# Small work of a projection job in three parts instead of one, in a hybrid attention decoder step

**Profiler page.** How to read it: one execution, slowest core, us unless ns; L and a number is a source line. 1 busy time by engine, 2 the same in 40 slices (tenths; PEclk the granted TensorE clock), 3 DMA queues, 4 the chain that set the end, 5 groups by cost and what they waited for, 6 DMA issues and landing times.

```text
span 609.6 us, 12243 instructions
## 1 busy us (share of the span) xinstructions
PE 579.4 (95%) x4534; PEld 472.8 (78%) x4534; DVE 401.9 (66%) x927; ACT 278.2 (46%) x605; POOL 151.5 (25%) x196
## 2 busy tenths in 40 slices
PE   3999999999999999999999999999999999999995
PEld 1488676776685987776775768998999999998784
DVE  0355015978879654887875764888766686857863
ACT  6233235232312425765756654354735454543443
POOL 1216450360350346544554430000000000000130
PEclk9889999999899989999999999999999999999999
DMA  9982632322432454100400305422434316085003
GB/s 313 384 309 57 252 124 78 101 80 69 147 100 74 138 141 130 47 2 11 129 3 28 114 1 139 139 85 55 138 70 131 78 40 169 1 285 173 1 28 120
DMA packets 52427, 68.37 MB, mean 112 GB/s; under 512 B 5089, under 2 KB 34969, under 8 KB 52208
## 3 DMA queue, kind: packets, MB, share of 16 engines
q1 hardware_dynamic: 49744, 56.85, 30.7%
q10 hardware_dynamic: 1808, 6.31, 2.9%
q0 software_dynamic: 816, 4.43, 1.8%
HBM read 62.99 MB, written 6.66 MB: 114 GB/s over the span
## 4 chain that ended last, share of the span: by engine, by line
PE 70%; DVE 19%; ACT 4%; issue 3%; DMA 1%; POOL 1%; SPq 0%; DVEq 0%; ACTq 0%; POOLq 0%
PE psum L1026 8%; PE psum L1244 8%; PE psum L1028 7%; PE psum L1027 7%; PE psum L1305 6%; PE psum L1567 5%; PE psum L1535 5%; PE psum L1490 5%; PE psum L1405 3%; PE psum L1052 2%; PE psum L1160 2%; DVE tab L2439 2%; DVE w_lo L2120 1%; DVE w_lo L2124 1%; PE psum L1041 1%
## 5 line engine op out<-in xcount | busy, mean ns | idle before, releaser
L1026 PE MATMUL psum<-w_hi,hT_hi 128*128 128x512 f32 (+3 forms) x192 | 70.7, 368 | 0.7 <-DVE rope_b L2177 0.4
L936 POOL TENSOR_TENSOR w_lo<-stage,w_hi 128x1024 fp32r<-128x1024 f32 (+2 forms) x22 | 44.2, 2011 | 108.9 <-ACT w_hi L1714 108.9
L1714 ACT ACTIVATE w_hi<-stage 128x1024 fp32r<-128x1024 f32 (+2 forms) x38 | 37.0, 974 | 71.9 <-PE psum L1028 39.8
L1028 PE MATMUL psum<-w_lo,hT_hi 128*128 128x512 f32 (+3 forms) x192 | 67.8, 353 | 0.0
L1027 PE MATMUL psum<-w_hi,hT_lo 128*128 128x512 f32 (+3 forms) x192 | 67.7, 353 | 0.0
L1017 POOL TENSOR_TENSOR y<-y,final_g 128x512 f32<-128x512 f32 (+1 forms) x5 | 7.8, 1582 | 211.0 <-ACT merged L2007 211.0
L1887 ACT ACTIVATE prob<-psum,softmax_stats 128x384 f32<-128x384 f32 (+2 forms) x96 | 49.3, 527 | 7.8 <-DVE softmax_stats L2316 7.7
L1026 PEld LDWEIGHTS psum<-w_hi,hT_hi 128*128 128x128 f32 x192 | 37.8, 197 | 10.8 <-issue 3.1
L997 POOL TENSOR_SCALAR prob<-prob,softmax_stats,gates 128x384 f32<-128x384 f32 (+2 forms) x64 | 38.5, 616 | 24.3 <-DVE softmax_stats L2363 24.3
L2316 DVE CUSTOM_DVE_ANT_0 psum<-psum,tab 128x128 f32<-128x128 f32 (+5 forms) x78 | 34.4, 488 | 11.7 <-PE psum L1490 8.0
L1028 PEld LDWEIGHTS psum<-w_lo,hT_hi 128*128 128x128 f32 x192 | 37.6, 196 | 4.5
(11 more groups left out here) (387 smaller groups left out, 1533.5 us busy)
## 6 DMA issues: line engine op xcount, KB each, us to landing
stage<-in_w_in SPq DMA_DIRECT2D x10, 1024.0 KB, 5.7
stage<-in_w_ada SPq DMA_DIRECT2D x8, 1024.0 KB, 10.2
stage<-in_w_in SPq DMA_DIRECT2D x10, 512.0 KB, 5.4
tab<-in_w_in SPq DMA_DIRECT2D x4, 1024.0 KB, 5.6
staging<-in_x_prompt ACTq DMA_DIRECT2D x4, 512.0 KB, 6.2
cached<-in_cache_nsa_kv SPq DMA_DIRECT2D x32, 64.0 KB, 2.3
stage<-in_cache_nsa_kv SPq DMA_DIRECT2D x16, 128.0 KB, 2.1
stage<-in_state_nsa_win_kv SPq DMA_DIRECT2D x2, 1024.0 KB, 6.4
```

The source lines that it names most:

```text
L936: last = pool.tensor_tensor(dst, src, hi.bitcast(F32), ALU.subtract)
L1026: mm(out, left[0], right[0], start=first, stop=False, skip_group_check=True)
L1028: return mm(out, left[0], right[1], start=False, stop=last, skip_group_check=True)
L1714: last = A(dst, src, ACT.Copy)
```

**Timings so far.**

| | us |
|---|---|
| median of 3 runs | 609.41 |
| lowest and highest run | 607.63, 610.99 |
| span of the profiled execution | 609.6 |
| TensorE matmul busy in it | 579.4 (95%) |
| VectorE busy | 401.9 (66%) |
| ScalarE busy | 278.2 (46%) |
| GpSimd busy | 151.5 (25%) |
| share of the chain of waits: TensorE, VectorE, ScalarE | 70%, 19%, 4% |

**Task.**

```python
h, gate_ada = ada_norm(x, c, norm_g, w_ada, b_ada)        # silu(c) @ w_ada + b_ada gives shift, scale, gate
nq, nkv, ng, nz, dq, dkv, iq, ik, iw, dz, mg = jnp.split(h @ w_in, cuts, axis=-1)
...
def compress(rows, pe, w1, w2):                            # blocks of 32 rows, stride 16
    blk = rows[:, blk_idx] + pe[None, None, :, None, :]
    flat = jnp.swapaxes(blk, 2, 3).reshape(Bx, n_cmp, G, CMP_BLOCK * HEAD_DIM)
    return jax.nn.silu(flat @ w1) @ w2
ck = compress(nsa_all[:, :, 0], cmp_pe[0], cmp_w1[0], cmp_w2[0])
cv = compress(nsa_all[:, :, 1], cmp_pe[1], cmp_w1[1], cmp_w2[1])
...
dots = jnp.einsum('bthd,bsd->bths', idx_q, idx_k) * (IDX_DIM ** -0.5)
score = jnp.einsum('bths,bth->bts', jax.nn.relu(dots), idx_w) * (IDX_HEADS ** -0.5)
score = jnp.where(causal[None], score, NEG)
_, sel = lax.top_k(score, topk)                            # 128 of 512 for the prompt, 65 of 260 for the samples
```

**Change tried.** The list of small work of each job is cut in three parts; part 0 stands behind the job's first piece, part 1 behind the second, part 2 behind the third. ScalarE splits weights between the parts. A few entries change places: the dots of tile 1 go from job 2 to job 1, "ck" from job 3 to job 4, "cvp" and "cvs" from job 4 to job 5. The top-k rounds are given by a table, so many behind each part, and the selection for the samples stands in job 4, behind part 2. The loads of "cmp_w1" come behind both halves of a job's weights, and the cached values are gathered ahead of the weights of job 4.

```diff
@@ -97,45 +97,39 @@


 def _plan_aux():
     aux = []

-    def add(at, kind, n, e):
-        aux.append((at, kind, n, e))
-
-    def queries(at, which, pairs):
-        for j in pairs:
-            add(at, "q", (which, j), "av"[j % 2])
-
-    for kind, n, e in (("mod", (4, 0), "a"), ("qi", 0, "a"), ("modT", (4, 0), "v"), ("qi", 1, "v"), ("ki", 0, "a"),
-                       ("si", 0, "v")):
-        add(1, kind, n, e)
-    for kind, n, e in (("cmpT", 0, "v"), ("cmpT", 1, "a"), ("k", SLC, "a"), ("kn", SLC, "v"), ("ikT", 0, "a"),
-                       ("ikT", 1, "v"), ("ikT", 2, "a"), ("ikT", 3, "v")):
-        add(2, kind, n, e)
-    for t in (1, 2, 3):
-        for h in range(4):
-            add(2, "dots", (t, h), "a")
-            if (t, h) == (1, 1):
-                add(2, "sdots", 0, "a")
-    add(2, "ssum", 0, "v")
-    queries(3, PLAIN, range(4))
-    add(3, "qs", PLAIN, "v")
-    queries(3, ROT, range(2))
-    for n in range(4):
-        add(3, "raw", (0, n), "av"[n % 2])
-    queries(3, ROT, range(2, 4))
-    for kind, n, e in (("qs", ROT, "v"), ("hid", 0, "a"), ("mod", (4, 1), "a"), ("ck", 0, "v"), ("modT", (4, 1), "v")):
-        add(3, kind, n, e)
-    queries(4, DSAQ, range(2))
-    for n in range(4):
-        add(4, "raw", (1, n), "av"[n % 2])
-    queries(4, DSAQ, range(2, 4))
-    for kind, n, e in (("qs", DSAQ, "v"), ("hid", 1, "a"), ("mod", (5, 0), "a"), ("cvp", 0, "v"), ("cvs", 0, "a"),
-                       ("cvs", 1, "v"), ("modT", (5, 0), "v")):
-        add(4, kind, n, e)
-    for kind, n, e in (("mod", (5, 1), "a"), ("selx", 0, "a"), ("selx", 1, "a"), ("modT", (5, 1), "v"),
-                       ("grow", 0, "v"), ("grow", 1, "v"), ("k", WIN, "a"), ("kn", WIN, "v")):
-        add(5, kind, n, e)
+    def add(job, part, *works):
+        aux.extend(((job, part), kind, n, e) for kind, n, e in works)
+    def queries(which, pairs):
+        return [("q", (which, j), "av"[j % 2]) for j in pairs]
+    def raws(which):
+        return [("raw", (which, n), "av"[n % 2]) for n in range(4)]
+    def dots(*tiles):
+        return [("dots", (t, h), "a") for t in tiles for h in range(4)]
+    add(1, 0, ("mod", (4, 0), "a"))
+    add(1, 1, ("qi", 0, "a"), ("qi", 1, "v"), ("ki", 0, "a"), ("si", 0, "v"))
+    add(1, 2, ("modT", (4, 0), "v"), *dots(1))
+    add(2, 0, ("ikT", 0, "a"), ("ikT", 1, "v"), ("ikT", 2, "a"), ("ikT", 3, "v"), ("sdots", 0, "a"))
+    add(2, 1, ("ssum", 0, "v"), ("cmpT", 0, "v"), ("cmpT", 1, "a"), ("k", SLC, "a"), ("kn", SLC, "v"), *dots(2))
+    add(2, 2, *dots(3))
+    add(3, 0, ("mod", (4, 1), "a"), *queries(PLAIN, range(4)), ("qs", PLAIN, "v"))
+    raw, q = raws(0), queries(ROT, range(4))
+    add(3, 1, ("modT", (4, 1), "v"), q[0], raw[1], raw[0], q[1], raw[2], raw[3])
+    add(3, 2, q[2], q[3], ("qs", ROT, "v"), ("hid", 0, "a"))
+    raw, q = raws(1), queries(DSAQ, range(4))
+    add(4, 0, ("mod", (5, 0), "a"), ("ck", 0, "v"), q[0], q[1])
+    add(4, 1, ("modT", (5, 0), "v"), q[2], raw[1], raw[0], q[3], raw[2], raw[3])
+    add(4, 2, ("qs", DSAQ, "v"), ("hid", 1, "a"))
+    add(5, 0, ("selx", 0, "a"), ("selx", 1, "a"), ("cvp", 0, "v"), ("cvs", 0, "a"), ("cvs", 1, "v"))
+    add(5, 1, ("mod", (5, 1), "a"), ("grow", 0, "v"), ("grow", 1, "v"))
+    add(5, 2, ("modT", (5, 1), "v"), ("k", WIN, "a"), ("kn", WIN, "v"))
     return aux


@@ -226,10 +220,10 @@
         LOADS.extend(("ada", c, h) for h in range(2))
         if c >= 2:
             LOADS.append(("w", 0, e))
-    for job, extra in ((1, [("ada", 4, 0)]), (2, []),
-                       (3, [("cmpw", 0, 0), ("ada", 4, 1)]),
-                       (4, [("cmpw", 1, 0), ("ada", 5, 0)]), (5, [("ada", 5, 1)])):
-        LOADS.extend([("w", job, 0), *extra, ("w", job, 1)])
+    for job, first, second in ((1, [("ada", 4, 0)], []), (2, [], []),
+                               (3, [("ada", 4, 1)], [("cmpw", 0, 0)]),
+                               (4, [("ada", 5, 0)], [("cmpw", 1, 0)]), (5, [("ada", 5, 1)], [])):
+        LOADS.extend([("w", job, 0), *first, ("w", job, 1), *second])
     LOADS.append(("w", 6, 0))
     LOADS.extend(("kv", b, T) for b, T in KV_ORDER)
     LOADS.append(("w", 6, 1))
@@ -261,7 +255,7 @@
 H_ORDER = [0, 1, 2, 3, 4, 5, KT, 6, 7]


-CACHED_BEFORE = [("w", 1, 1), ("w", 3, 0), ("cmpw", 1, 0)]
+CACHED_BEFORE = [("w", 1, 1), ("w", 3, 0), ("w", 4, 0)]


 def slot(i):
@@ -586,7 +580,7 @@
             eng.wait_ge(aux_act if e == "a" else aux_dve, sum(x[3] == e for x in AUX[:i + 1]))

         def aux_last_read(job):
-            return sum(x[0] <= job + 1 for x in AUX)
+            return sum(x[0][0] <= job + 1 for x in AUX)

         def job_pieces(job):
             return range(FIRST[job], FIRST[job + 1])
@@ -1187,8 +1181,8 @@
                         if final and t < 3:
                             last.then_inc(t_done if job < G0 else g_done, 1)
                     last.then_inc(piece_used, 1)
-                    if q == 0 and job < G0:
-                        aux(job)
+                    if q < 3 and job < G0:
+                        aux(job, q)
                     if JOBS[job] == ("y", 0) and q in (1, 2):
                         residual_gate(q - 1)

@@ -1318,7 +1312,7 @@
                     last = pe.transpose(out[0:m, P * t:P * t + P], pick(t), ident)
                 return last

-            def aux(slot):
+            def aux(*slot):
                 for i, (at, kind, n, _) in enumerate(AUX):
                     if at != slot:
                         continue
@@ -1824,8 +1818,8 @@
                     moves(kind, n, src, lambda o, x: A(o, x, ACT.Copy)).then_inc(*tell(aux_act))

             for job in range(G0):
-                aux(job)
-                for n in before_evac(job):
+                for third, n in enumerate(before_evac(job)):
+                    aux(job, third)
                     split_hi(n)
                 read_tiles(job)
                 for n in after_evac(job):
@@ -2212,11 +2206,6 @@
                         else:
                             tt(dst, dst, part_t, ALU.add).then_inc(*tell(aux_dve))
                         continue
-                    if kind == "ck":
-                        rounds(2, 8)
-                    elif kind == "cvp":
-                        rounds(2, 4)
-                        rounds(3, 4)
                     dve.wait_ge(aux_done, i + 1)
                     if kind == "ssum":
                         tt(scoreS[:, :], src[0:NS, 0:NKS], tb("midx", NS), ALU.add).then_inc(*tell(aux_dve))
@@ -2240,6 +2229,7 @@
                 link(dve.match_replace(out=row, in_to_replace=top8[0:n, :], in_values=row, imm_value=TAKEN))

             def rounds(t, count):
+                own()
                 for _ in range(count):
                     take_top(score[:, t - 1, 0:P * (t + 1)], P)

@@ -2276,15 +2266,17 @@
                                        imm_value=TAKEN))
                 mask_rest(scoreS[:, :]).then_inc(*tell(sel_made))

+            ROUNDS = {(1, 2): (1, 4), (2, 0): (1, 4), (2, 1): (1, 4), (2, 2): (1, 4), (3, 0): (2, 4), (3, 1): (2, 4),
+                      (3, 2): (2, 8), (4, 0): (3, 2), (4, 1): (3, 3), (5, 0): (3, 2), (5, 1): (3, 2), (5, 2): (3, 3)}
             for job in range(G0):
-                aux(job)
-                if job == 2:
-                    rounds(1, 16)
-                elif job == 3:
-                    select_samples()
-                    rounds(2, 4)
-                elif job > 3:
-                    rounds(3, 4)
+                for third in range(3):
+                    aux(job, third)
+                    if (job, third) == (4, 2):
+                        select_samples()
+                    elif (job, third) in ROUNDS:
+                        rounds(*ROUNDS[job, third])
                 read_tiles(job)
             dve.wait_ge(t_act, act_tiles(J_WIN, 3))

```

**Outcome.** The edit cost 0.69% of the run time.

The changed kernel takes 613.39 us (median of 6 runs, 611.84 to 616.57) beside 609.66 us of the kernel before (6 runs): 1.0069 times its time, with a 95% interval of 1.0047 to 1.0091. It is slower by 0.7%, where 605.0 us was forecast. The profiled execution of the changed kernel was one of its slower ones (615.87 us; span 614.1 us).

A forecast was written before the change was run, and what follows sets the result against it. TensorE was taken to set the time in the projection stretch. Gains of 1.2 + 1.0 + 1.0 + 2.0 = 5.2 us, less 1.0 us of charges, gave 4.2 us and 605.0 us, range 600.0 to 611.0 us.

The forecast's parts named there:

- the reordered loads: Projection jobs' weight loads: each still has a job's part to land in; 0.5 us charged for next weights waiting.
- the wait at the compressed keys: At L1411, right behind the hidden layer's activation: TensorE's 1.2 us wait was expected to go.
- 2.0 us for the clock: Projection stretch: with the idle time, some 2 us of the 3.4 us of lowered TensorE clock would go.
- waits for the turned cache rows: At L1395 in the projection stretch: most of TensorE's 1.4 us wait would go, summed as 1.0 us.
- smaller waits: Between neighbouring small operations in the projection stretch, such as L1353: about 1 us of waits would go.
- the 0.5 us charged for them: VectorE's top-k rounds, grouped two to eight behind each part beside large multiplications or the hidden layer: 0.5 us cost.
- The slower case: Narrow jobs: rounds outlast short blocks, late copies cost 7.5 us and clock 1.5 us: 614.2 us; over 0.5% slower, 0.13.

The follow-up runs named there:

- A better table: Rounds table with fewer rounds behind most jobs' last parts, samples' selection in job 3: 609.17 us with gather moved whole; another such table, gather in two: 604.97 us.
- the split ahead of the last part: Gather in two with third rounds table, plus ScalarE splitting the next stage's first weights ahead of its small-work copies in job 5's last part: 603.4 us, ratio 0.9884.

**Why the prediction was wrong.**

The forecast was 605.0 us, 4.2 us of gain; measured were 613.39 us, 3.7 us of loss.

**The step that failed: the loads.** The forecast charged the reordered loads 0.5 us, on the ground that each still had a job's part of time to land in. That holds for the landing of one load, and leaves out that the loads go through one queue in order. In it stands a gather of 16 transfers, one every 1.26 us, 20.15 us in all. The changed kernel has it straight ahead of the first weights of job 4. The gather starts at 153.75 us, the weights leave at 174.01 us, and TensorE, done with job 3 at 175.8 us, waits 4.53 us for them. Behind the wait the clock was low (0.57 in 180 to 182 us): from start to start, the samples' multiplications took 1.9 instead of 1.0 us, and the next block of 24 took 3.9 us where the kernel with the gather cut in two has 3.6 us. That is 5.8 us of this trace, where 0.5 us was charged.

This is the main cause, and it was shown from both sides. With the same gather cut in two, 12 transfers for the most part in a gap where the next load couldn't start anyway and 4 behind that load, the changed kernel took 606.88 us, 6.5 us less (ratio to the kernel before 0.996 instead of 1.0069). With nothing but the place of the gather taken over into the kernel before, that took 615.83 us, 6.3 us more. With the gather moved as a whole behind the weights, nothing was won (613.39 us), for the next load in the queue came late then and was waited for 3.6 us, and the clock fell there too.

The Trainium skill says in "DMA: Bandwidth & Descriptors", section "Rules for kernel authors", that spreading transfers over several issuing engines saves only sequencer issue time. The trace shows such issue time on the path, 20.15 us of it ahead of one load. Whether another issuing engine would have taken it off the path was not tried.

**The gain was real, but made in large part of other things.** With the loss of the gather away, the rest of the change was worth 3.2 us by the medians (606.88 beside 610.08 us of the kernel before, measured with it) and 2.4 us by the ratio of 0.996 (0.9936 to 0.9984). That this lies near the forecast's 4.2 us is partly luck, as the parts show. The forecast had 1.2 us for the wait at the compressed keys, 1.0 and 1.0 us for other waits and 2.0 us for the clock. The table divides the stretch from the start of job 1's small work to the first product of the stage behind the jobs, in us. It is worked out from the timelines, one trace of each: start to start of successive matmuls, less the idle time ahead of the second; pauses under 0.15 us stay with the operation ahead of them.

| | before | changed | changed, gather in two |
|---|---|---|---|
| large multiplications | 91.7 | 92.0 | 89.7 |
| samples | 9.1 | 10.0 | 9.1 |
| hidden layer | 18.4 | 17.7 | 17.7 |
| transposes | 19.1 | 16.5 | 16.5 |
| dots | 12.5 | 13.0 | 11.8 |
| modulation and rest | 14.0 | 13.4 | 13.4 |
| idle | 7.0 | 13.4 | 8.9 |
| sum | 171.8 | 175.9 | 167.0 |

The first and the last column differ by 4.8 us, the medians by 3.2 us. Of the 8.9 us between the last two columns 3.2 us are no effect of the gather: a lowered clock in job 2 of the changed kernel's trace (see the end of this part).

- The wait of 1.2 us at the compressed keys went, as forecast. ScalarE takes 2.0 us there from the first instruction of its activation to the end, 1.28 us of it the load of a function table. It took the boundary between parts: with that entry alone moved in the kernel before, a wait of 1.9 us came at the entry behind, and the time was 610.94 us, no gain.
- The waits for the turned cache rows did not go, though the forecast had 1.0 us for them: 1.4 us in the kernel before, and 0.7 us at the entries behind them, became 1.9 us. The forecast took such a wait for one on the operation just before, which a block of multiplications in between would hide. It is a wait for a PSUM bank: the small work takes turns in three banks, so each entry needs the copy of the one three places ahead. In the changed kernel such an entry starts at 151.88 us, as VectorE's copy of the entry three ahead (150.09 us, 1.74 us long) ends. Seven entries of small work, six of them transposes of this kind, still follow each other in one part.
- The 1.0 us for smaller waits did not come either. The wait of 1.0 us that the forecast named (L1353, now L1347) is still 1.0 us, within one part; the samples' dots wait another 1.0 us, since the change put them right behind the turned keys; and the starts of jobs 2 and 3 have new waits of 0.9 and 1.0 us. Idle time rose by 1.9 us even with the gather in two.
- What the forecast didn't have at all: the small operations themselves take less time in three parts than in one, 4.7 us in sum (transposes 2.6, hidden layer 0.7, dots 0.7, the others 0.7). Pauses between them that the list of waits doesn't show belong to it; what makes it up was not tested by itself.
- Lowered clock: some 2 us of the large multiplications, as forecast. The block behind the small work of job 3, 7.3 us long in the kernel before and in two variants of it with the small work in one part, is 5.7 us in the changed kernel, and none of the eight traces with three parts has a lowered clock there.

**The rounds were not the loss.** In the changed kernel VectorE is in its rounds when it should read the tiles that open the next job: TensorE waits 0.9 us at job 2, 1.0 us at job 3 and 1.35 us behind the jobs, and with the rounds left out these waits are gone. But with them left out the changed kernel took 610.81 us, 2.6 us less, and the kernel before took 606.89 us, 3.2 us less than its own 610.08 us. So the new places of the rounds cost no more than the old ones, and the 0.5 us charged for them doesn't explain the miss. A better table did win: 609.17 instead of 613.39 us with the gather moved as a whole, and 604.97 instead of 606.88 us with it in two. The slower case that the forecast allowed for, at 614.2 us, looked at late copies within the short parts; its time is near the measured one by luck, for its mechanism is not what happened.

**The lowered clock in job 2** of the changed kernel's trace (0.87 in 100 to 120 us, a block of 7.8 instead of 5.8 us) is in none of the seven traces of kernels made from it. The execution profiled took 615.87 us, 2.5 us more than the median. So it is most likely no part of the measured difference, though with one trace of that kernel this isn't shown.

**What to carry to other kernels.**

When loads are reordered, ask of each queue what stands ahead and when it can start and be issued, not only when a load can land: a run of small transfers holds every later load by its issue time, and belongs where the load behind it is not wanted soon, or can't start yet. The same gather cost nothing that shows in the kernel before, with a load behind it that was wanted late. Wherever small work is spread over a job, leave its last part light on the engine that must read the job's tiles. And when a wait between two small operations is to be hidden, first see whether it is for data or for a buffer that comes free. If it is for data, put a long block behind the producer; here moving only the consumer handed the wait to its neighbour.

With the gather in two, the last parts lightened, the split ahead of the last part and the samples' dots behind a block, the changed kernel took 602.3 us, 1.2% less than the kernel before (0.9864 to 0.9902).

**What the runs showed of the hardware.**

- A gather transfer of 64 KB whose page number is read from a table took 1.26 us of the queue's time, of which the issue instruction was 0.54 us, while a single weight load of 1 MB took 0.37 to 0.60 us of it. A gather transfer had landed 2.3 us after its issue (median), a load of 1 MB after 5.4 to 5.9 us.
- After an idle time of 3.6 to 4.7 us of TensorE the granted clock was lower in each of the four kernels that had one (0.57 in 180 to 182 us of the changed kernel), and the matmuls right behind it took close to twice their time (the samples' 1.9 instead of 1.0 us from start to start), as at 1.2 instead of 2.4 GHz. Behind waits of about 1 us it fell in some traces and not in others: the wait of 1.2 us at the compressed keys has 0.67 behind it in the kernel before, and 1.00 in the same kernel without rounds.
- The table load of ScalarE ahead of an activation took 1.28 us; it started at 170.54 us, 0.02 us behind the end of the activation before it, and the next activation started at 171.84 us. The Trainium skill, "ScalarE: Activation LUTs", section "What ACT_TABLE_LOAD costs", has about 1283 ns for it, which the trace bears out, and a drain of about 1380 ns with it at every change of table set, which isn't to be seen here.
